# Front projection in 512-column slices, each in two pieces of four K tiles

**Trace summary.** The page is one execution under the profiler, slowest core; times in us unless marked ns, Lnnn a source line. Parts: engine busy times, 40 slices in busy tenths (PEclk is TensorE's granted clock), DMA queues, the critical chain, the costliest instruction groups (busy, mean ns, idle before and its releaser), DMA issues. The chain is left out here.

```text
span 1839.3 us, 54848 instructions
## 1 busy us (share of the span) xinstructions
PE 1654.4 (90%) x16925; PEld 870.2 (47%) x16926; DVE 1187.2 (65%) x2018; ACT 978.5 (53%) x1772; POOL 405.2 (22%) x466
## 2 busy tenths in 40 slices
PE   6999889869899999989997899999896569998897
PEld 3999754423333333324432233333331246877753
DVE  4885453647677777757774577767662565964664
ACT  4334442157577777757764577767562434534411
POOL 0000000023233333323332233333221400620000
PEclk9999999879899999999998899999996779999999
DMA  9773474095989999997599999999999742211101
GB/s 334 264 243 105 156 166 200 35 394 216 424 336 391 421 424 424 423 424 304 221 422 426 426 424 404 423 425 416 424 425 426 284 145 69 80 47 49 61 2 46
DMA packets 136789, 520.87 MB, mean 283 GB/s; under 512 B 20211, under 2 KB 59140, under 8 KB 87429
## 3 DMA queue, kind: packets, MB, share of 16 engines
q1 hardware_dynamic: 118180, 487.87, 66.7%
q0 software_dynamic: 18240, 31.46, 4.7%
q10 hardware_dynamic: 290, 0.48, 0.1%
HBM read 494.73 MB, written 24.91 MB: 283 GB/s over the span
## 5 line engine op out<-in xcount | busy, mean ns | idle before, releaser
L1892 DVE COPY ring<-staging 128x1024 f32 (+1 forms) x956 | 645.5, 695 | 308.1 <-SPq L1647 126.3
L1815 ACT ACTIVATE ring<-staging 128x512 f32 (+1 forms) x956 | 588.3, 629 | 351.4 <-PE banks L1757 134.1
L1757 PE MATMUL banks<-staging,rowsT 128*32 (+1 forms) x1268 | 598.2, 619 | 68.3 <-DVE ring L1892 64.8
L1757 PE MATMUL banks<-ring,rowsT 128*32 128x512 f32 x3840 | 608.6, 622 | 0.0
L1757 PEld LDWEIGHTS banks<-staging,rowsT 128*32 128x32 f32 x1268 | 125.6, 110 | 470.5 <-issue 454.0
L1780 PE MATMUL banks<-staging,hiddenT 128*32 x1280 | 297.5, 385 | 2.4 <-ACT ring L1815 1.2
L1780 PE MATMUL banks<-ring,hiddenT 128*32 128x256 f32 x3840 | 299.0, 386 | 0.0
L1780 PEld LDWEIGHTS banks<-staging,hiddenT 128*32 128x32 f32 x1280 | 132.9, 111 | 172.5 <-issue 91.3
L1695 POOL COPY rows_leaving<-y_rows 128x256 f32<-128x256 f32 x79 | 47.7, 603 | 495.3 <-ACT y_rows L1838 495.3
L606 PE MATMUL banks<-w_in_hi,hT 128*128 128x256 f32 (+1 forms) x768 | 147.7, 292 | 2.4 <-issue 2.4
L1780 PEld LDWEIGHTS banks<-ring,hiddenT 128*32 128x32 f32 x3840 | 147.8, 111 | 0.0
(11 more groups left out here) (438 smaller groups left out, 1986.1 us busy)
## 6 DMA issues: line engine op xcount, KB each, us to landing
staging<-in_w_gate_up SPq DMA_DIRECT2D x250, 1024.0 KB, 12.6
staging<-in_w_down SPq DMA_DIRECT2D x128, 1024.0 KB, 12.6
stage<-in_w_mod SPq DMA_DIRECT2D x21, 1024.0 KB, 6.2
stage<-in_w_in SPq DMA_DIRECT2D x25, 512.0 KB, 3.8
stage<-in_w_in SPq DMA_DIRECT2D x11, 1024.0 KB, 5.9
expert_rows<-rows_leaving POOLq DMA_DIRECT2D x79, 128.0 KB
expert_rows<-catT SPq DMA_DIRECT2D x1, 7936.0 KB
early<-in_w_gate_up SPq DMA_DIRECT2D x6, 1024.0 KB
```

What stands on the lines that cost most here:

```text
L1757: mm = pe.matmul(k.bank(0)[c * SLOTS:(c + 1) * SLOTS, :], rowsT[:, q % 2, row], w, start=first and q == 0, stop=not first and q == KT - 1, ...
L1815: act.activation(ring[:, pos % RING, BY_ACT], staged(i, e, pos, 3 * PART, PART), ACT.Copy).then_inc(act_filled, 1)
L1892: dve.tensor_copy(ring[:, pos % RING, BY_DVE], staged(i, e, pos, PART, 2 * PART)).then_inc(dve_filled, 1)
```

**Timings so far.**

| | us |
|---|---|
| median of 3 runs | 1840.21 (1835.92 to 1840.44) |
| profiled execution | 1840.87 |
| its span | 1839.3 |
| PE busy | 1654.4 (90%) |
| DVE busy | 1187.2 (65%) |
| ACT busy | 978.5 (53%) |

**Reference program.**

```
mod = jax.nn.silu(c) @ w_mod[l] + b_mod[l]
shift1, scale1, gate1, shift2, scale2, gate2 = jnp.split(mod[:, None, :], N_MOD, axis=-1)
h = rms_norm(x, g_pre_mix[l]) * (1.0 + scale1) + shift1
...  # inside hybrid_mixer: the projection of h, split into columns of these widths
IN_SPLITS = (ATT_WIDTH, ATT_WIDTH, ATT_WIDTH, GLA_KEY_WIDTH, GLA_KEY_WIDTH,
             GLA_VAL_WIDTH, GLA_VAL_WIDTH, GLA_GATE_RANK)
```

**Modification.** Five slices now have 512 columns and are cut along K into two pieces of four K tiles, so a piece has the bytes of a slice of before; two slices, of 272 and 256 columns, stay whole. That makes again twelve pieces (PIECES), loaded, rounded and multiplied one after the other, in the same order of columns. A piece that ends its slice (`ends`) counts in proj_ps, and its tiles are copied out, 512 columns at once; one that doesn't counts in half_ps, by which ACT knows that its buffer is free. The first piece stands in `items` ahead of the second half of the scale block, and ACT rounds it ahead of modulate(0). On DVE the second half of the scale products is cut in its two parts, with low(0) and turned_low(0) between them and low(1) right behind. On PE scale_sums(1) and shift_cols(1) move into project(0), behind token tile 1. `products` takes each K tile as one instruction of 512 columns, each waiting for the one before.

```diff
-    WM = 256
-    NIN = D_IN // WM
-    WIDE = D_IN - (NIN - 1) * WM
-    SLICES = (0, 1, 2, 3, NIN - 1, 6, 7, 8, 9, 4, 5, 10)
-    LR_AT, LAST = SLICES.index(NIN - 1), NIN - 1
+    WM = 512
+    NARROW = 256
+    WIDE = D_IN - RG - NARROW
+    HALVES = (range(0, KT // 2), range(KT // 2, KT))
+    WHOLE = range(KT)
+    SLICES = ((QA, WM), (KA, WM), (RG + NARROW, WIDE), (QG, WM), (VG, WM), (VA, WM), (RG, NARROW))
+    PIECES = [(s, rows) for s, (_, w) in enumerate(SLICES) for rows in (HALVES if w == WM else (WHOLE,))]
+    NIN = len(PIECES)
+    ends = lambda j: PIECES[j][1][-1] == KT - 1
+    slice_of = lambda j: PIECES[j][0]
...
-        items = []
-        for half in range(HEAD):
-            items += [("shift", half, 0), ("scale", half, 0), ("shift", half, 1), ("scale", half, 1)]
-        items += [("in", 0, 0), ("in", 1, 0)]
+        items = [("shift", 0, 0), ("scale", 0, 0), ("shift", 0, 1), ("scale", 0, 1), ("shift", 1, 0), ("in", 0, 0),
+                 ("scale", 1, 0), ("shift", 1, 1), ("scale", 1, 1), ("in", 1, 0)]
...
+        def multiplied(eng, j):
+
+            if ends(j):
+                eng.wait_ge(proj_ps, (slice_of(j) + 1) * NT)
+            else:
+                eng.wait_ge(half_ps, slice_of(j) + 1 - (slice_of(j) > 2))
...
-                        w = w_in[:, :, first(j):first(j) + width(j)]
+                        at = PIECES[j][1]
+                        w = w_in[:, at[0]:at[-1] + 1, first(j):first(j) + width(j)]
...
                     if j >= 2:
-                        act.wait_ge(proj_ps, (j - 1) * NT)
+                        multiplied(act, j - 2)
                     act.activation(of_slice(w_hi, j), weights(n), ACT.Copy).then_inc(w_high, 1)
...
                 shift_copy(0)
+                high(0)
                 modulate(0)
-                high(0)
                 shift_copy(1)
+                high(1)
                 modulate(1)
-                high(1)
...
-                def project(j, qs=range(KT)):
-                    w = width(j)
+                def project(j):
+                    w, rows = width(j), PIECES[j][1]
                     pe.wait_ge(w_ready, j + 1)
                     hi, lo = of_slice(w_hi, j), of_slice(w_lo, j)
                     for t in range(NT):
-                        if j:
-                            pe.wait_ge(proj_done, (j - 1) * NT + t + 1)
+                        if slice_of(j) and rows[0] == 0:
+                            pe.wait_ge(proj_done, (slice_of(j) - 1) * NT + t + 1)
                         tt = slice(t * P, (t + 1) * P)
-                        for q in qs:
-                            if j == 0 and t == 0:
+                        for n, q in enumerate(rows):
+                            if slice_of(j) == 0 and t == 0:
                                 pe.wait_ge(hT_ready, q + 1)
                             for a, b in ((0, hi), (0, lo), (1, hi)):
-                                mm = pe.matmul(k.bank(4 + t)[:, 0:w], hT[:, a, q, tt], b[:, q, :],
+                                mm = pe.matmul(k.bank(4 + t)[:, 0:w], hT[:, a, q, tt], b[:, n, :],
                                                start=(q == 0 and a == 0 and b is hi),
                                                stop=(q == KT - 1 and a == 1))
-                        if q == KT - 1:
+                        if ends(j):
                             mm.then_inc(proj_ps, 1)
-                            beside(j, t)
+                        elif t == NT - 1:
+                            mm.then_inc(half_ps, 1)
+                        if j == 0 and t == 1:
+                            scale_sums(1)
+                            shift_cols(1)
+                        beside(j, t)
...
-                scale_sums(1)
-                shift_cols(1)
                 pe.wait_ge(xT_ready, 2 * NT)
-                project(0, range(0, KT // 2))
-                project(0, range(KT // 2, KT))
+                project(0)
                 project(1)
...
-                        for side in range(2):
-                            at = slice(side * WB // 2, (side + 1) * WB // 2)
-                            if part == 0 and q == 0 and first is None:
-                                ins = dve.tensor_scalar(a[:, at], w[:, at], c, None, ALU.mult)
-                            else:
-                                before = first if part == 0 and q == 0 else a
-                                ins = dve.scalar_tensor_tensor(a[:, at], w[:, at], c, before[:, at],
-                                                               ALU.mult, ALU.add)
-                            other_side(ins)
-                    dve.wait_ge(k.dve_chain.sem, k.dve_chain.n)
+                        if part == 0 and q == 0 and first is None:
+                            chain(dve.tensor_scalar(a, w, c, None, ALU.mult))
+                        else:
+                            before = first if part == 0 and q == 0 else a
+                            chain(dve.scalar_tensor_tensor(a, w, c, before, ALU.mult, ALU.add))
...
-                scale_products(0)
+                scale_products(0, 0)
+                scale_products(0, 1)
                 columns(0)
                 dve.wait_ge(normed_ready, NT)
                 dve.memset(lrT, 1.0).then_inc(lr_set, 1)
-                scale_products(1)
+                scale_products(1, 0)
+                low(0)
                 turned_low(0)
-                low(0)
+                scale_products(1, 1)
+                low(1)
                 columns(1)
                 turned_low(1)
-                low(1)
```

More of the change, by code:

```diff
@@ L346, in stage_front @@
         proj_ps = sem("proj_ps")
+        half_ps = sem("proj_half_ps")
         proj_done = sem("proj_done")
@@ L349, in stage_front @@
         w_mod = d["w_mod"].rearrange("(k p) n -> p k n", p=P)
-        width = lambda j: WIDE if SLICES[j] == NIN - 1 else WM
-        first = lambda j: SLICES[j] * WM
-        items = []
-        for half in range(HEAD):
-            items += [("shift", half, 0), ("scale", half, 0), ("shift", half, 1), ("scale", half, 1)]
-        items += [("in", 0, 0), ("in", 1, 0)]
+        width = lambda j: SLICES[slice_of(j)][1]
+        first = lambda j: SLICES[slice_of(j)][0]
+        tiles_of = lambda j: len(PIECES[j][1])
+        items = [("shift", 0, 0), ("scale", 0, 0), ("shift", 0, 1), ("scale", 0, 1), ("shift", 1, 0), ("in", 0, 0),
+                 ("scale", 1, 0), ("shift", 1, 1), ("scale", 1, 1), ("in", 1, 0)]
         for j in range(2, NIN):
@@ L374, in weights @@
             if n in (3, 4):
+                assert kind != "in"
                 return k.proj[:, 2 * n - 6:2 * n - 4, 0:2 * WB].rearrange("p t (k n) -> p t k n", k=2)
@@ L378, in weights @@
             if kind == "in":
-                return stage[:, place(n), 0:KT * width(j)].rearrange("p (k n) -> p k n", k=KT)
+                return stage[:, place(n), 0:tiles_of(j) * width(j)].rearrange("p (k n) -> p k n", k=tiles_of(j))
             return stage[:, place(n), 0:KT // 2 * WB].rearrange("p (k n) -> p k n", k=KT // 2)
@@ L389, in of_slice @@
         def of_slice(w, j):
-            return w[:, j % 2, 0:KT * width(j)].rearrange("p (k n) -> p k n", k=KT)
+            return w[:, j % 2, 0:tiles_of(j) * width(j)].rearrange("p (k n) -> p k n", k=tiles_of(j))
+        def multiplied(eng, j):
[3 more added lines that the diff above has]
+                eng.wait_ge(half_ps, slice_of(j) + 1 - (slice_of(j) > 2))
         with nc.Block() as block:
@@ L537, in _ @@
                     for t in range(NT):
[L538 to L543, removed]
+                        if ends(j):
+                            act.wait_ge(proj_ps, slice_of(j) * NT + t + 1)
+                            kind = ACT.Silu if first(j) >= RG else ACT.Copy
+                            same = NARROW if first(j) >= RG else WM
+                            out = k.proj[:, t, first(j):first(j) + width(j)]
+                            if width(j) > same:
+                                act.activation(out[:, same:], k.bank(4 + t)[:, same:width(j)], ACT.Copy)
+                            act.activation(out[:, 0:same], k.bank(4 + t)[:, 0:same], kind).then_inc(proj_done, 1)
                         beside(j, t)
@@ L728, in _ @@
                 chain = k.dve_chain.on(dve)
-                other_side = k.dve_chain.on(dve, 1)
                 dve.memset(k.eps[:, 0:1], EPS).then_inc(eps_set, 1)
@@ L744, in products, with scale_products @@
                         c = silu_c[:, KT // 2 * part + q:KT // 2 * part + q + 1]
-                        for side in range(2):
-                            at = slice(side * WB // 2, (side + 1) * WB // 2)
-                            if part == 0 and q == 0 and first is None:
-                                ins = dve.tensor_scalar(a[:, at], w[:, at], c, None, ALU.mult)
-                            else:
-                                before = first if part == 0 and q == 0 else a
```

(19 more changed lines are left out.)

**Estimate beforehand.** PE's matmuls were taken to bound the front from 42 us. Saving 6.7 us by the end of piece 1 and 5.1 behind it, 11.8 in all, gave 1828.4 us against the median of 1840.21; range 1823.5 to 1835.0.

**Outcome.** New time over old: 0.9948, so faster.

| us | before | changed |
|---|---|---|
| median, same chip | 1837.51 (6 runs, 1835.91 to 1840.44) | 1829.14 (6 runs, 1824.32 to 1831.13) |
| profiled execution | 1840.87 | 1824.32 |
| its span | 1839.3 | 1822.7 |
| first projection matmul | 42.01 | 37.39 |
| first row sum | 67.45 | 61.29 |

The ratio is 0.9948, 95% interval 0.9934 to 0.9963: faster by 8.4 us on these medians, by 6.8 to 12.1 with the interval. The forecast was 1828.4, and its range, 1823.5 to 1835.0, held the time. The front itself, up to the first load of the next stage, became 10.75 us shorter in this pair of traces, where 11.8 were forecast.

A forecast was written before the change was run, and what follows sets the result against it.

The forecast's parts named there:

- The gap and the clock: Before the first projection matmul: the 2.45 us wait of PE goes, and the clock, 0.50 there before, stays full.
- low clock: Rival at the projection's start: the clock falls, 2.4 us lost, 1830.8 us in all; chance 0.12.
- The start: First w_in piece loaded and rounded earlier: the first projection matmul starts at 37.0 us instead of 42.0.
- late start: Rival: item 6, part 1 or the second piece comes late, up to 2.0 us or as much again, 1830.4 to 1832.4; chance 0.09.
- The chain of slacks: Inside piece 0: column sums, modulate(1), then the first low row at 48.7 us, needed at 49.8; 1.1 us of slack.
- Width: Projection matmuls of 512 columns, three in 0.68 us: a piece takes 10.88 instead of 11.52 us, 5.1 us over eight pieces.
- The sum: Whole front: 6.7 us saved by the end of piece 1 and 5.1 behind it, 11.8 us.
- Products: Second half of DVE's scale products: a chained 512-wide one takes 0.72 us, upper bound 0.84.
- The ring: Buffers of w_in pieces from piece 2 on: a place needs 10.1 us against 11.4, slack 1.3 us.
- not passed on: Rival behind the front: its saving does not reach the total time; held excluded by the barrier at 204.94 us, no chance given.

The follow-up runs named there:

- wide_only: Changed kernel with slices still wide, but the list, ACT's and DVE's order and the column sums' place as before the change: 1832.06 us, ratio 0.9954.
- sums_ahead: Changed kernel with scale_sums(1) and shift_cols(1) put back ahead of the projection on PE: 1836.25 us, ratio 0.9979.
- warm_again: Changed kernel with nine extra PE matmuls on zeros ahead of the first transfer's arrival, in a second set of runs: 1827.32 us, ratio 0.9942.
- two_halves: Changed kernel with each 512-wide matmul of the front issued as two of 256 columns: 1832.53 us, ratio 0.9964.
- half_products: Changed kernel with DVE's products back to two instructions of 256 columns for each K tile: 1829.26 us in a single run.
- ring_twice: Changed kernel with ACT's rounding and DVE's low part done twice for each piece from the third on: 1840.24 us in a single run.

**Why the prediction was right.**

- **The gap and the clock.** Forecast: the gap goes and the clock stays at 1.00. So it came. wide_only brought both back by undoing the start alone, and sums_ahead brought back a longer gap and a longer low stretch by undoing one place in PE's order. The rival "low clock" did not occur, nor did the gap it starts from. In sums_ahead the clock fell within a wait of 4.57 us. That the gap of before, 2.45 us, is enough by itself is not shown: sixteen one-column matmuls stand right ahead of it, and in warm_again the clock fell behind such a group without a wait. The change removed the gap and also put the sums between wide matmuls.
- **The start.** Forecast 37.0, came 37.39, 37.14 and 36.71 in three executions. In the first the last shift sums began at 33.86 for 33.37: its first transfer landed 0.33 us later, and the first shift sums took 0.15 more. Item 6 was in time, so the rival "late start" did not occur.
- **The chain of slacks.** Forecast: column sums after tile 1 at 42.4 to 44.7, first low row of the second half at 48.7, with 1.1 us to spare. Came: 42.98 to 44.84, and DVE's first of four rows, 0.69 each, from 48.70, done at about 49.4. Piece 0 ends near 50.3 (37.39 + 11.0 + 1.9), so 0.9 us was left. The prediction calls this slack the smallest of the chain, but its own 0.6 us ahead of the first matmul was smaller, and 0.4 was left there.
- **Width, the term that was mis-sized.** The groups of three came every 0.68 as taken from the earlier trace rows, but a whole piece takes 11.0, not 10.88: 61.29 - 37.39 = 23.9 for two with 1.9 of sums in them. Six of 256 in two_halves give 11.6 in the same way (62.13 - 37.03 = 25.1), not 11.52. The difference is 0.58 to 0.6 a piece, where 0.64 was forecast. Behind the first row sum the front saved 137.49 - 132.90 = 4.6 us, not 5.1.
- **The sum.** 11.8 less 0.5 for the eight pieces, 0.2 for the first two and 0.4 for the later start is 10.7; the pair of traces has 10.75.
- **Products.** 0.80 for a chained 512-wide one, where 0.72 was taken and 0.84 was the upper bound. It cost nothing, as half_products shows.
- **The ring.** ACT waits up to 7.29 us for a ring piece and PE for none; the forecast slack of 1.3 us was enough. (A piece landed in 5.4 us on the median, where 5.9 was taken.) ring_twice shows what lies behind it: waits of PE, at 10.9 us for six.
- **Passed on.** The front's 10.75 to 11.5 us lie within the interval of the medians' gain (6.8 to 12.1 us), but all three differences of medians, 8.4 to 10.7, lie below. So the rival "not passed on" is excluded in the main, and a loss of 1 or 2 us behind the front is not. The profiled pair itself differs by 16.6 us, and that is more than the change gave: 2.5 us came from the mixers, whose clock was 0.95 in the one and 1.00 in the other, 2.3 from the second block and 1.2 from the experts. The stretch of the second block alone took 396.13 and 391.10 us in two executions of the same kernel before.
- **Luck.** That the forecast met the measured median within 0.7 us is luck in good part. Later runs moved the median of before from 1840.21 to 1837.51; 11.8 less than that is 1825.7, and 1829.14 came. The mechanism was right, and the gain was forecast too large.

**What to carry to other kernels.**

A gap of the bound engine costs more than its length when the clock falls with it (wide_only: 2.32 us of gap, and 2.3 more at the low clock), so a short wait at the head of a long stream is worth removing even for added work inside the stream. When a load is pulled ahead, work that depended on what it overtook must be moved behind the stream's first part too: with the sums left ahead, nine tenths of the gain in the front were gone (9.66 of 10.75 us). Judge such a change by the stage it touches in several traces, since the other stages moved by 2 to 5 us from one execution to the next.

**What the runs showed of the hardware that was not expected.**

- Six waits of PE of 0.41 to 3.07 us in ring_twice brought one fall of the clock; it came after work had resumed (1.00 at 92 to 93, 0.50 at 94 to 95). Why that one, stays open.
- In warm_again the clock fell without a wait: it was 0.50 from 30 to 33 us, behind sixteen one-column matmuls. Behind the same group it stayed at 1.00 in the other traces. Whether these matmuls brought the fall stays open.
- In sums_ahead PE worked from 42.74 on without a gap, and the clock was still 0.50 at 50 to 52 us. Sixteen one-column matmuls stood first; in wide_only, with the sums ahead of the gap, the clock was back by 48. Whether those matmuls or the longer wait is the reason stays open.
- A chained 512-wide scalar_tensor_tensor took 0.80 us where a chained 512-wide tensor_tensor takes 0.72. (Chained: each waits for the one before.)
